# Turning and routing the last row tile before its norm, with its norm and two mask products on GpSimd

## The chip, the cores and the metric

The kernel runs on one core of one Trainium2 chip. The metric is the device time of one execution in microseconds, the median over the runs. Every number in this document comes from a run or from one profiled execution on that chip.

## The reference, cut to what matters

One inference step of a one-layer encoder: norm, input projection, two mixers of attention, output projection with the residual, and then a mixture of experts on the normed rows. All of it is float32. What the change touches is the step between the residual and the experts:

```python
def _rmsnorm(x, g):
    y = xf * lax.rsqrt(jnp.mean(xf * xf, axis=-1, keepdims=True) + RMS_EPS)
    return (y * g.astype(jnp.float32)).astype(x.dtype)
...
    x = x + jnp.einsum('nle,ed->nld', jnp.concatenate([oa, ob], axis=-1), w_out)
    return x + _hier_moe(_rmsnorm(x, norm2), w_rg, b_rg, w_re, b_re, w_gate, w_up, w_down)
...
    g_logits = jnp.einsum('td,dg->tg', t, w_rg) + b_rg        # 4 groups, the best one is taken
    e_logits = jnp.einsum('td,gde->tge', t, w_re) + b_re      # 8 experts per group, the best two
    ...
    out = out + jnp.matmul(silu(t @ w_gate) * (t @ w_up) * gate, w_down)   # over 32 experts
```

There are 1024 prompt rows and 32 sample rows of width 1024. The root of the norm is one number per row and the gain `norm2` one number per column, so the logits may be made from the un-normed rows with the gain in the router's matrix, and multiplied by the root afterwards.

## The kernel before, in words

The five engines and the DMA queues each run their own list of instructions, in the order in which the code writes them, and wait for each other on semaphores. Rows go in nine tiles of 128; the tile places are processed in the order 0 to 6, then the sample tile (`SAMPLE`, 7), then the last prompt tile (`LAST`, 8). Stage A (to about 280 us) projects and norms, stage B (to about 590 us) is attention, with the output projection of earlier tiles woven in. Between about 590 and 636 us lies the turn-over to the experts, and from 635.72 us to the end the expert stage: 24 steps of 128 row slots (`gate_up`, `down`, `hidden_t` on TensorE), whose weights stream through a ring of seven buffers.

The turn-over, by engine:

- **TensorE** makes the output projection of the last tile in two halves of 512 columns (`last_out(0)`, `last_out(1)`, one matmul pair per 128-row chunk, line 1775), then fills time with matmuls nobody reads (`keep_busy`, line 1460), turns the normed rows of the last tile (`turn_h2`, 1632), makes the router's logits (`router`, 1642), turns them back (`turn_logits`, 1650), and multiplies one-hot masks into the table that gives each expert slot its row and weight (`in_row`, `in_block`, line 1803 for the seven early tiles, 1814 for the two late ones). `positions` (1781) counts, per expert, the rows ahead of each row. Then `keep_busy(20)`, a small matmul (1874), the turning of the gathered rows (`rows_t`, 1826) and `gate_up(0)` (1843).
- **VectorE** adds the residual (`residual`, 1155), norms (`norm_row`, 1178), makes the masks (`row_masks` 1324, `block_masks` 1328 to 1330), copies PSUM, and runs the choice of group and experts as a long chain of small instructions (`choose_group` to `find_slots`, lines 1250 to 1317), for tiles 0 to 6 (`EARLY`) and then for the two late tiles. `s_slot` says that the slot table stands (1364, 1365).
- **ScalarE** squares and takes the root (`squares_out`, 977, `rstd`, 736 and 737), copies PSUM, and for the last tile issues two stores on its own DMA queue: the residual rows to `y` (980) and, once VectorE has normed them, the normed rows to `h_rows` (984).
- **GpSimd** has nothing to do in the turn-over until `s_slot`; then it issues the indirect DMAs that gather each expert step's rows from `h_rows` (658) and, later, add the result to `y` (669). The first gather also waits until the last tile's `h_rows` store has landed (`s_h2o`).
- **SyncE's queue** loads the experts' weights (`load_expert`, 582): experts 1 to 4 from about 589 us on, expert 5 when `last_out` is done, because it goes where `w_out` lay, and expert 6 when VectorE has finished its routing work (`s_free`, behind the first gathered rows).

The order of these pieces is written out by hand. In the listing below, `norm_row(LAST)` is the part that the change takes from VectorE.

Of the kernel before, what the change touches and what calls it, by code (L numbers as in the profile page):

```python
# [22 lines left out]
ALU = mybir.AluOpType  # L23
# [3 lines left out]
D = 1024  # L27
P = 128
# [84 lines left out]
def build(nc, d, o):  # L113
    ctx = ExitStack()
    with ctx:
# [27 lines left out]
        ss26, rs26 = place(26), place(26)  # L143
        negm = place(2 * 16).rearrange("p (b c) -> p b c", b=2)
# [223 lines left out]
        s_gx = sem("group_shifted")  # L368
        s_gxe = sem("group_exp")
        s_v12 = sem("top2_difference")  # L370
# [130 lines left out]
        def _(sp_):  # L501
# [66 lines left out]
            for dst, name in ((c_valid, "valid"), (c_far, "far"), (c_token, "token"), (c_part, "part"), (tri, "tri"),  # L568
                              (ones, "ones")):
                sp_.dma_start(dst, d[name]).then_inc(s_rload, 16)  # L570
# [53 lines left out]
        def _(pool):  # L624
# [25 lines left out]
            nc.gpsimd.tensor_tensor(sum_r, ident[:, 0:NR], ident[:, HD:HD + NR], ALU.add).then_inc(s_rm, 1)  # L650
            pool.wait_ge(s_rv, NT)
# [3 lines left out]
            pool.wait_ge(s_slot, 1)  # L655
# [32 lines left out]
            chain = Chain(pool, s_pool)  # L688
# [29 lines left out]
        def _(act):  # L718
# [232 lines left out]
            def choice_exps(n):  # L951

                t0, t1 = ((0, EARLY), (EARLY, NT))[n]
                act.wait_ge(s_gx, n + 1)
                nc.scalar.activation(gex[:, t0:t1], gex[:, t0:t1], ACT.Exp).then_inc(s_gxe, 1)

            def second_exps(n):

                t0, t1 = ((0, EARLY), (EARLY, NT))[n]
                act.wait_ge(s_v12, n + 1)  # L960
# [10 lines left out]
            for r in range(2):  # L971
# [4 lines left out]
            act.wait_ge(s_x2, 2 * NT)  # L976
            chain.link(nc.scalar.activation(turned[SAMPLE % 2].rearrange("p k c -> p (k c)"), row[:, LAST], ACT.Square, scale=D ** -0.5,
                                            accum_out=ss2))
            rstd(rs2, ss2).then_inc(s_s2, 1)
            act.dma_start(o["y"][TILE[LAST] * P:(TILE[LAST] + 1) * P, :], row[:, LAST]).then_inc(s_x2o, 16)  # L980
            act.wait_ge(s_t2, 2 * LAST + 1)
            nc.scalar.activation(turned[LAST % 2][:, 0:4], bank(6).rearrange("p (g c) -> p g c", g=4), ACT.Copy).then_inc(s_h2a, 1)
            act.wait_ge(s_h2, NT)
# [55 lines left out]
        def _(dve):  # L1039
# [128 lines left out]
            def logits_out(t):  # L1168
                dve.wait_ge(s_lg, t + 1)
                made = bank(6, 256, 256 + NR) if t == LAST else logits_ps  # L1170
                nc.vector.tensor_tensor(logits[:, t], made, rbias, ALU.add).then_inc(s_rv, 1)
# [69 lines left out]
            dve.wait_ge(s_rload, 16 * 10)  # L1241
# [32 lines left out]
            def choose_second(t0, t1):  # L1274
                v1_, eq_, idx_, oh1_, m2_, v2_, oh2_, e12_ = (x[:, t0:t1] for x in (v1, eq, idx2, oh1, m2, v2, oh2, e12))
                top_one(m2_, v2_, eq_, idx_, oh2_, c_iota.unsqueeze(1).broadcast_to([P, t1 - t0, NE]), NE)
                tt_(e12_, v2_, v1_, ALU.subtract).then_inc(s_v12, 1)
# [67 lines left out]
            find_slots(0, EARLY)  # L1345
            residual(LAST, 1, 7)
            row_masks(0, 2 * EARLY, in_row)
            norm_row(LAST)
            dve.wait_ge(s_h2o[SAMPLE % 2], 16 * (SAMPLE // 2 + 1))
# [666 lines left out]
```

## Time and profile before

| what | value |
|---|---|
| median of 3 runs | 931.97 us |
| lowest and highest | 931.42 and 932.86 us |
| the profiled execution's own time | 931.08 us |
| its span in the profile | 929.3 us |
| TensorE busy, share of the span | 97% |
| VectorE, ScalarE, GpSimd busy | 39%, 33%, 9% |
| mean granted TensorE clock | 0.996 |
| HBM read and written | 147.10 and 24.41 MB |

The span is the time from the first to the last instruction of the profiled execution; some 1.8 us lie around it. TensorE's share says that it is nearly always at work, but it also counts `keep_busy`, so it doesn't tell which stretch is waiting. That is read from the chain of waits and from the engines' instructions in order of time.

### The profile page before, as it was taken

How to read it: one execution, taken by the hardware profiler on the slowest of the kernel's cores; microseconds unless marked ns; L12 is line 12 of the kernel's file. 1: busy time of each engine (PE TensorE's matmuls, PEld its weight loads, DVE VectorE, ACT ScalarE, POOL GpSimd, SP SyncE). 2: the span in 40 equal slices, each digit the busy share in tenths (PEclk: the TensorE clock that was granted, in tenths of full speed). 3: DMA queues.
4: the chain of work that ended last, by engine and by line, in shares of the span. 5: the costliest groups of instructions: out<-in, count | busy, mean ns of one | idle time of the engine just before them, and what ended most of it. 6: DMA issues, size and time to landing. Idle time of an engine off the chain costs nothing.

```text
span 929.3 us, 15306 instructions
## 1 busy us (share of the span) xinstructions
PE 905.0 (97%) x6005; PEld 466.6 (50%) x6005; DVE 357.8 (39%) x964; ACT 305.4 (33%) x875; POOL 86.6 (9%) x72
## 2 busy tenths in 40 slices
PE   9999999999999899999999999999999999999996
PEld 5545545554447556566666655575333333333333
DVE  0126333234455554656556445774111111111130
ACT  2112221221516665756656556311111111111110
POOL 1000000000020000000000000002222222222111
PEclk9999999999999999999999999999999999999998
DMA  9313110110138201201101041797999999999942
GB/s 357 153 45 120 46 45 0 45 45 4 43 113 324 71 23 46 69 24 47 53 17 69 24 182 68 285 417 286 389 385 388 390 388 391 388 390 381 385 148 42
DMA packets 35156, 164.62 MB, mean 177 GB/s; under 512 B 7888, under 2 KB 9968, under 8 KB 22288
## 3 DMA queue, kind: packets, MB, share of 16 engines
q1 hardware_dynamic: 25632, 143.31, 38.7%
q0 software_dynamic: 6912, 17.32, 7.5%
q10 hardware_dynamic: 2544, 3.05, 1.0%
q8 instruction: 47, 0.77, 0.4%
q14 instruction: 21, 0.17, 0.1%
HBM read 147.10 MB, written 24.41 MB: 185 GB/s over the span
## 4 chain that ended last, share of the span: by engine, by line
PE 93%; DVE 3%; issue 1%; ACT 1%; DMA 1%; DVEq 0%; ACTq 0%
PE ps L1468 20%; PE ps L1843 18%; PE ps L1677 10%; PE ps L1861 9%; PE ps L1486 7%; PE ps L1613 6%; PE ps L1579 5%; PE ps L1593 5%; PE ps L1826 3%; PE ps L1775 2%; PE ps L1527 1%; PE ps L1642 1%; PE ps L1502 1%; PE ps L1695 1%; DVE arena L1201 1%
## 5 line engine op out<-in xcount | busy, mean ns | idle before, releaser
L1468 PE MATMUL ps<-arena 128*128 128x512 f32 (+1 forms) x480 | 186.9, 549 | 0.0
L1843 PE MATMUL ps<-arena 128*32 128x512 f32 x1536 | 170.3, 593 | 0.8 <-ACT arena L992 0.8
L1468 PEld LDWEIGHTS ps<-arena 128*128 128x128 f32 x480 | 90.3, 189 | 92.3 <-issue 89.6
L1677 PE MATMUL ps<-arena 128*128 128x512 f32 x224 | 114.1, 594 | 0.2 <-DVE arena L1155 0.2
L1843 PEld LDWEIGHTS ps<-arena 128*32 128x32 f32 x1536 | 47.3, 109 | 105.4 <-issue 104.3
L876 ACT ACTIVATE arena<-arena 128x256 f32<-128x256 f32 (+6 forms) x144 | 83.0, 577 | 17.5 <-DVE arena L1201 16.6
L1861 PE MATMUL ps<-arena 128*32 128x512 f32 x768 | 87.0, 592 | 0.6 <-ACT arena L1015 0.6
L1120 DVE COPY arena<-ps 128x256 f32<-128x256 f32 (+2 forms) x108 | 46.7, 433 | 97.5 <-PE ps L1593 96.8
L1201 DVE CUSTOM_DVE_ANT_0 arena<-ps,arena 128x256 f32<-128x256 f32 (+6 forms) x144 | 75.0, 540 | 1.4 <-PE ps L1579 1.1
L1416 DVE SCALAR_TENSOR_TENSOR arena<-ps,arena 128x256 f32<-128x256 f32 x24 | 11.6, 485 | 160.2 <-ACT arena L1009 160.2
L1593 PEld LDWEIGHTS ps<-arena 128*128 128x128 f32 (+1 forms) x400 | 44.3, 138 | 48.7 <-issue 35.4
L1593 PE MATMUL ps<-arena 128*128 128x128 f32 (+1 forms) x400 | 64.4, 280 | 3.1 <-ACT arena L861 1.4
L1486 PE MATMUL ps<-arena 128*128 128x512 f32 (+1 forms) x160 | 62.3, 550 | 0.0
L1057 DVE TENSOR_TENSOR arena<-arena 128x640 f32<-128x640 f32 (+1 forms) x18 | 20.6, 1143 | 106.8 <-ACT arena L773 56.6
L658 POOL DMA_INDIRECT arena<-h_rows,arena x24 | 25.1, 1045 | 364.7 <-DVE arena L1365 347.0
L1009 ACT ACTIVATE arena<-ps 128x256 f32<-128x256 f32 x24 | 9.3, 385 | 150.5 <-PE ps L1843 150.5
L669 POOL DMA_INDIRECT out_y<-arena x24 | 38.0, 1583 | 210.2 <-issue 152.1
L1613 PEld LDWEIGHTS ps<-arena 128*64 128x64 f32 (+1 forms) x800 | 42.9, 136 | 26.8 <-issue 17.2
L1613 PE MATMUL ps<-arena 128*64 128x128 f32 (+1 forms) x800 | 53.7, 278 | 2.0 <-DVE arena L1120 2.0
L775 ACT ACTIVATE arena<-ps,arena 128x512 f32<-128x512 f32 (+1 forms) x28 | 19.3, 689 | 109.1 <-PE ps L1468 108.1
L861 ACT ACTIVATE arena<-ps 128x256 f32<-128x256 f32 (+1 forms) x92 | 32.4, 352 | 67.2 <-PE ps L1593 67.0
L1861 PEld LDWEIGHTS ps<-arena 128*32 128x32 f32 x768 | 25.1, 109 | 57.6 <-issue 56.8
(175 smaller groups left out, 929.9 us busy)
## 6 DMA issues: line engine op xcount, KB each, us to landing
arena<-in_wexp SPq DMA_DIRECT2D x92, 1024.0 KB, 22.3
arena<-in_x SPq DMA_DIRECT2D x18, 512.0 KB, 4.4
arena<-in_w_in SPq DMA_DIRECT2D x3, 2048.0 KB, 24.0
arena<-in_xT SPq DMA_DIRECT2D x9, 512.0 KB, 3.6
arena<-in_w_out SPq DMA_DIRECT2D x1, 4096.0 KB, 14.5
out_y<-arena SPq DMA_DIRECT2D x8, 512.0 KB, 2.6
h_rows<-arena SPq DMA_DIRECT2D x8, 512.0 KB, 3.0
arena<-in_wexp SPq DMA_DIRECT2D x8, 512.0 KB, 20.6
```

The source lines that it names most:

```text
L669: pool.indirect_dma_start(out=o["y"], out_offset=bass.IndirectOffsetOnAxis(ap=slot_token[:, s:s + 1], axis=0), in_=yb[:, (s + 1) % 2], in_ ...
L876: nc.scalar.activation(sp[:, i, 0:width], sp[:, i, 0:width], ACT.Exp, scale=-1.0, bias=shift, accum_out=psum_e[:, t % 2, c:c + 1]).then_in ...
L1120: ins = nc.vector.tensor_copy(pt_of(m, r)[:, 0:full * P], bank(4, 0, full * P))
L1201: nc.vector.tensor_tensor_reduce(out=sp[:, i, 0:width], in0=ps[:, at:at + width], in1=add, scale=-1.0, scalar=nsinks[:, h:h + 1] if m == 0 ...
L1468: ins = mm(bank(Z_BANK[c], 0, CHUNK[c]), xt[:, j, k, :], w_in[:, a:a + CHUNK[c]], start=(k == 0), stop=(k == KD - 1))
L1486: ins = mm(bank((Z_BANK, SECOND_BANK)[j][c], 0, CHUNK[c]), xt[:, j, k, :], w_in[:, a:a + CHUNK[c]], start=(k == 0), stop=(k == KD - 1))
L1579: ins = mm(ps[:, at:at + step], q, kt[:, col:col + step], start=True, stop=True)
L1593: ins = nc.tensor.transpose(bank(b, at * P, at * P + P)[0:n], sp[:, 2 * m + r, c:c + n], ident)
L1613: ins = mm(pv_ps[r * HD:(r + 1) * HD, m * P:m * P + P], kv, pt_of(m, r)[0:n, i * P:i * P + P], start=(i == 0), stop=(i == len(tiles) - 1), ...
L1677: ins = mm(bank(6), turned[t % 2][:, c], w_out[:, c, 512 * n:512 * n + 512], start=(c == 0), stop=(c == KD - 1))
L1843: ins = mm(bank(s % 2)[u:u + UNIT], xgt[:, s % 2, k, u:u + UNIT], stored(expert_of(s, q), k * 512), start=(k == 0), stop=(k == KD - 1), ti ...
L1861: ins = mm(bank(5 + n)[u:u + UNIT], hdt[:, s % 2, f, u:u + UNIT], stored(expert_of(s, q), a), start=(f == 0), stop=(f == 1), tile_position ...
```

## The change

1. Column gains go into the router's matrix: `g2t` (new input, 128 x 8, loaded on SyncE's queue with the routing constants) is multiplied into `wr` on GpSimd once the sample tile has been routed.
2. The last tile's rows are turned straight from the residual (`turn_last`), un-normed: chunks 0 to 3 after the first residual half, within `last_out(1)`, chunks 4 to 7 after the second half, into banks 7 and 3, copied out by ScalarE and VectorE side by side. The router runs in two halves as well. `keep_busy(17)` goes; four short ones stay.
3. VectorE multiplies the logits by the root (`logits_out`). The squares are summed in halves on ScalarE.
4. GpSimd makes the normed rows (`row * g2`, then `* rs2`) that are stored to `h_rows`, and the two products of the early block masks (`in_block`). VectorE keeps the comparison `hot_block` and `row_masks`, and makes both before the second residual half.
5. `last_out(1)` is cut at other chunks, so that `positions(0, EARLY)` comes two chunks earlier. `s_slot` counts one more.

```diff
 ss26, rs26 = place(26), place(26)
+g2t = ss26[:, 0:KD]
 negm = place(2 * 16).rearrange("p (b c) -> p b c", b=2)
...
     for dst, name in ((c_valid, "valid"), (c_far, "far"), (c_token, "token"), (c_part, "part"), (tri, "tri"),
-                      (ones, "ones")):
+                      (ones, "ones"), (g2t, "g2t")):
         sp_.dma_start(dst, d[name]).then_inc(s_rload, 16)
...
     nc.gpsimd.tensor_tensor(sum_r, ident[:, 0:NR], ident[:, HD:HD + NR], ALU.add).then_inc(s_rm, 1)
+    pool.wait_ge(s_rload, 16 * 11)
+    for r in range(2):
+        pool.wait_ge(s_r[r], SAMPLE + 1)
+    nc.gpsimd.tensor_tensor(wr, wr, g2t.unsqueeze(2).broadcast_to([P, KD, NR]), ALU.mult).then_inc(s_rm, 1)
+    pool.wait_ge(s_h2o[SAMPLE % 2], 16 * (SAMPLE // 2 + 1))
+    pool.wait_ge(s_slot, 1)
+    chain = Chain(pool, s_pool)
+    def over_steps(x):
+        return x.rearrange("p t k -> p (t k)")[:, 0:2 * EARLY].unsqueeze(2).broadcast_to([P, 2 * EARLY, NSTEP])
+    nc.gpsimd.tensor_tensor(in_block[:, :, 0], hot_block, over_steps(c_token), ALU.mult)
+    nc.gpsimd.tensor_tensor(in_block[:, :, 1], hot_block, over_steps(w12), ALU.mult).then_inc(s_inb, 1)
+    pool.wait_ge(s_x2, 2 * NT)
+    pool.wait_ge(s_h2o[LAST % 2], 16 * (LAST // 2))
+    chain.link(nc.gpsimd.tensor_tensor(h2[:, LAST % 2], row[:, LAST], g2, ALU.mult))
+    pool.wait_ge(s_s2, NT)
+    nc.gpsimd.tensor_scalar(h2[:, LAST % 2], h2[:, LAST % 2], rs2, None, ALU.mult).then_inc(s_h2, 1)
     pool.wait_ge(s_rv, NT)
     pool.wait_ge(s_h2o[0], 16 * 5)
     pool.wait_ge(s_h2o[1], 16 * 4)
     row_bound = pool.to_reg(ROWS - 1)
-    pool.wait_ge(s_slot, 1)
+    pool.wait_ge(s_slot, 2)
...
         t0, t1 = ((0, EARLY), (EARLY, NT))[n]
-        act.wait_ge(s_gx, n + 1)
+        act.wait_ge(s_gx, 2 * n + 1)
         nc.scalar.activation(gex[:, t0:t1], gex[:, t0:t1], ACT.Exp).then_inc(s_gxe, 1)
     def second_exps(n):
         t0, t1 = ((0, EARLY), (EARLY, NT))[n]
-        act.wait_ge(s_v12, n + 1)
+        act.wait_ge(s_gx, 2 * n + 2)
         nc.scalar.activation(e12[:, t0:t1], e12[:, t0:t1], ACT.Exp).then_inc(s_v12e, 1)
...
     second_exps(0)
-    act.wait_ge(s_x2, 2 * NT)
-    chain.link(nc.scalar.activation(turned[SAMPLE % 2].rearrange("p k c -> p (k c)"), row[:, LAST], ACT.Square, scale=D ** -0.5,
-                                    accum_out=ss2))
-    rstd(rs2, ss2).then_inc(s_s2, 1)
-    act.dma_start(o["y"][TILE[LAST] * P:(TILE[LAST] + 1) * P, :], row[:, LAST]).then_inc(s_x2o, 16)
+    spare = turned[SAMPLE % 2].rearrange("p k c -> p (k c)")
+    act.wait_ge(s_x2, 2 * LAST + 1)
+    chain.link(nc.scalar.activation(spare[:, 0:512], row[:, LAST, 0:512], ACT.Square, scale=D ** -0.5, accum_out=sso[:, 0:1]))
+    chain.link(nc.scalar.activation(rsx[:, 0:1], sso[:, 0:1], ACT.Identity, bias=eps))
     act.wait_ge(s_t2, 2 * LAST + 1)
     nc.scalar.activation(turned[LAST % 2][:, 0:4], bank(6).rearrange("p (g c) -> p g c", g=4), ACT.Copy).then_inc(s_h2a, 1)
+    act.wait_ge(s_t2, 2 * NT)
+    nc.scalar.activation(turned[LAST % 2][:, 4:6], bank(7, 0, 2 * P).rearrange("p (g c) -> p g c", g=2), ACT.Copy).then_inc(s_h2a, 1)
+    chain.link(nc.scalar.activation(spare[:, 512:D], row[:, LAST, 512:D], ACT.Square, scale=D ** -0.5, accum_out=sso[:, 1:2]))
+    chain.link(nc.scalar.activation(rs2, sso[:, 1:2], ACT.Ln, bias=rsx[:, 0:1]))
+    nc.scalar.activation(rs2, rs2, ACT.Exp, scale=-0.5).then_inc(s_s2, 1)
+    act.dma_start(o["y"][TILE[LAST] * P:(TILE[LAST] + 1) * P, :], row[:, LAST]).then_inc(s_x2o, 16)
     act.wait_ge(s_h2, NT)
...
         dve.wait_ge(s_lg, t + 1)
-        made = bank(6, 256, 256 + NR) if t == LAST else logits_ps
-        nc.vector.tensor_tensor(logits[:, t], made, rbias, ALU.add).then_inc(s_rv, 1)
+        if t == LAST:
+            dve.wait_ge(s_s2, NT)
+            nc.vector.scalar_tensor_tensor(logits[:, t], bank(6, 256, 256 + NR), rs2, rbias, ALU.mult, ALU.add).then_inc(s_rv, 1)
+            return
+        nc.vector.tensor_tensor(logits[:, t], logits_ps, rbias, ALU.add).then_inc(s_rv, 1)
...
         top_one(m2_, v2_, eq_, idx_, oh2_, c_iota.unsqueeze(1).broadcast_to([P, t1 - t0, NE]), NE)
-        tt_(e12_, v2_, v1_, ALU.subtract).then_inc(s_v12, 1)
+        tt_(e12_, v2_, v1_, ALU.subtract).then_inc(s_gx, 1)
...
     find_slots(0, EARLY)
+    tt_(hot_block, pairs(slotbf, 0, 2 * EARLY, NSTEP), c_block.unsqueeze(1).broadcast_to([P, 2 * EARLY, NSTEP]),
+        ALU.is_equal).then_inc(s_slot, 1)
+    row_masks(0, 2 * EARLY, in_row).then_inc(s_in, 1)
     residual(LAST, 1, 7)
-    row_masks(0, 2 * EARLY, in_row)
-    norm_row(LAST)
-    dve.wait_ge(s_h2o[SAMPLE % 2], 16 * (SAMPLE // 2 + 1))
-    block_masks(0, 2 * EARLY, in_block, hot_block, s_in)
     dve.wait_ge(s_t2, 2 * NT)
-    nc.vector.tensor_copy(turned[LAST % 2][:, 4:8], bank(7).rearrange("p (g c) -> p g c", g=4)).then_inc(s_h2v, 1)
+    nc.vector.tensor_copy(turned[LAST % 2][:, 6:8], bank(3, 0, 2 * P).rearrange("p (g c) -> p g c", g=2)).then_inc(s_h2v, 1)
     logits_t_out(LAST)
...
-    def router(t):
-        pe.wait_ge(s_h2a, 2 * t + (1 if t == LAST else 2))
+    def router(t, c0=0, c1=KD):
+        pe.wait_ge(s_h2a, 2 * t + (1 if c1 <= 4 else 2))
         if t == LAST:
-            pe.wait_ge(s_h2v, 1)
+            pe.wait_ge(s_h2v if c0 else s_rm, 1 if c0 else 3)
         made = bank(6, 0, P) if t == LAST else router_ps
-        for c in range(KD):
+        for c in range(c0, c1):
             r = c % 2
...
     turn_logits(SAMPLE)
-    last_out(1, 0, 4)
+    def turn_last(chunks, b):
+        for i, k in enumerate(chunks):
+            ins = nc.tensor.transpose(bank(b, i * P, i * P + P), row[:, LAST, k * P:k * P + P], ident)
+        return ins
+    last_out(1, 0, 2)
     pe.wait_ge(s_mb, 1)
     positions(0, EARLY).then_inc(s_cum, 1)
-    last_out(1, 4, KD).then_inc(s_op, 1)
-    keep_busy(17)
-    pe.wait_ge(s_h2, NT)
-    for half in range(2):
-        turn_h2(LAST, half, 6 + half)
-    keep_busy(3)
-    router(LAST)
+    last_out(1, 2, 6)
+    pe.wait_ge(s_x2, 2 * LAST + 1)
+    turn_last(range(4), 6).then_inc(s_t2, 1)
+    last_out(1, 6, KD).then_inc(s_op, 1)
+    router(LAST, 0, 4)
+    keep_busy(2)
+    pe.wait_ge(s_x2, 2 * NT)
+    turn_last((4, 5), 7)
+    turn_last((6, 7), 3).then_inc(s_t2, 1)
+    keep_busy(2)
+    router(LAST, 4, KD)
     keep_busy(2)
     turn_logits(LAST)
     pe.wait_ge(s_in, 1)
+    pe.wait_ge(s_inb, 1)
     for n in range(2 * EARLY):
...
     keep_busy(20)
-    pe.wait_ge(s_slot, 2)
+    pe.wait_ge(s_slot, 3)
...
     L["g2"] = a["norm2"][0]
+    L["g2t"] = a["norm2"][0].reshape(KD, P).T
     wre = a["w_router_expert"][0].transpose(1, 2, 0).reshape(D, NE)
```

How the order moves on TensorE, between the second half of the output projection and the last `keep_busy` ahead of the experts (L1775 and L1803 are `last_out`, L1781 and L1809 `positions`, L1460 and L1488 `keep_busy`, L1642 and L1670 the router). Before:

```order
L1775 MATMUL ps<-arena 128x512 x4
L1781 MATMUL ps<-arena 128x32 x28
L1775 MATMUL ps<-arena 128x512 x4
L1460 MATMUL ps<-arena 128x128 x17
L1632 MATMUL ps<-arena 128x128 x8
L1460 MATMUL ps<-arena 128x128 x3
L1642 MATMUL ps<-arena 36x128 x8
L1460 MATMUL ps<-arena 128x128 x2
L1650 MATMUL ps<-arena 128x36
```

And now (L1819 is `turn_last`):

```order
L1803 MATMUL ps<-arena 128x512 x2
L1809 MATMUL ps<-arena 128x32 x28
L1803 MATMUL ps<-arena 128x512 x4
L1819 MATMUL ps<-arena 128x128 x4
L1803 MATMUL ps<-arena 128x512 x2
L1670 MATMUL ps<-arena 36x128 x4
L1488 MATMUL ps<-arena 128x128 x2
L1819 MATMUL ps<-arena 128x128 x4
L1488 MATMUL ps<-arena 128x128 x2
L1670 MATMUL ps<-arena 36x128 x4
L1488 MATMUL ps<-arena 128x128 x2
L1678 MATMUL ps<-arena 128x36
```

The count of positions has moved ahead by two chunks, half of the turning and half of the router have moved ahead of the second residual, and 17 filling matmuls are gone.

On VectorE, from the end of the early slots to the late choice. Before (L1155 residual, L1324 row masks, L1178 norm, L1328 to L1330 block masks, L1352 the copy of the turned rows):

```order
L1305 CAST arena<-arena 128x14
L1155 TENSOR_TENSOR arena<-ps,arena 128x512
L1324 TENSOR_TENSOR arena<-arena 128x1792
L1178 SCALAR_TENSOR_TENSOR arena<-arena 128x1024
L1328 TENSOR_TENSOR arena<-arena 128x336
L1329 TENSOR_TENSOR arena<-arena 128x14x24
L1330 TENSOR_TENSOR arena<-arena 128x14x24
L1352 COPY arena<-ps 128x512
L1165 COPY arena<-ps 36x128 x2
L1171 TENSOR_TENSOR arena<-ps,arena 128x36
```

And now:

```order
L1334 CAST arena<-arena 128x14
L1375 TENSOR_TENSOR arena<-arena 128x336
L1353 TENSOR_TENSOR arena<-arena 128x1792
L1181 TENSOR_TENSOR arena<-ps,arena 128x512
L1380 COPY arena<-ps 128x256
L1191 COPY arena<-ps 36x128 x2
L1198 SCALAR_TENSOR_TENSOR arena<-ps,arena 128x36
```

Between the residual and the logits one copy of half the width is left; the masks stand ahead of the residual.

On GpSimd, ahead of the gathers, now (L651 and L680 were there before, with nothing between them):

```order
L651 TENSOR_TENSOR arena<-arena 128x36
L655 TENSOR_TENSOR arena<-arena 128x288
L664 TENSOR_TENSOR arena<-arena 128x14x24
L665 TENSOR_TENSOR arena<-arena 128x14x24
L669 TENSOR_TENSOR arena<-arena 128x1024
L671 ISA
L671 TENSOR_SCALAR arena<-arena 128x1024
L680 DMA arena<-h_rows,arena 128x1024 x5
```

Five instructions on data stand ahead of the gathers on GpSimd: the router's gains, the two mask products and the two products of the norm.

## Rows read from the trace of the kernel before

**Rows 1.** The page: the span and the busy time of the engines.
```profile
span 929.3 us, 15306 instructions
PE 905.0 (97%) x6005; PEld 466.6 (50%) x6005; DVE 357.8 (39%) x964; ACT 305.4 (33%) x875; POOL 86.6 (9%) x72
```

**Rows 2.** Windows: stretch and length, busy us by engine, PEclk, DMA share, GB/s.
```profile
619.00:629.00 10.00, 8.74 (x96) 8.36 (x95) 7.74 (x42) 1.70 (x3) 0.00 (x0) 1.00 1.01 423
...
632.70:636.00 3.30, 1.99 (x17) 1.24 (x19) 1.01 (x5) 0.60 (x1) 0.84 (x1) 1.00 0.37 130
```

**Rows 3.** Chain that ended last, 601 to 636 us: start us, us, what.
```profile
601.73 3.51 PE ps L1775 x8
605.24 0.69 PE ps L1781 x28
605.93 3.54 PE ps L1775 x8
...
610.18 2.02 DVE arena L1324
...
615.52 1.09 PE ps L1642 x16
...
618.03 0.17 DVE arena L1250
...
629.05 4.70 DMA arena<-h_rows,arena
...
635.72 3.65 PE ps L1843 x32
```

**Rows 4.** ScalarE in order of time, 584 to 615 us: start us, us, instruction, idle before.
```profile
584.53 0.39 ACT L861 ACTIVATE arena<-ps 128x256 f32<-128x256 f32 x1 [1.05 <-PE ps L1593]
...
589.29 0.63 ACT L888 ACTIVATE arena<-arena 128x512 f32<-128x512 f32 x1 [1.46 <-DVE arena L1137]
...
611.81 0.37 ACTq L980 DMA_DIRECT2D out_y<-arena  x1
...
614.14 0.33 ACTq L984 DMA_DIRECT2D h_rows<-arena  x1
```

**Rows 5.** Line 980 (store to y), landing of its DMA; line 984 (store to h_rows) below.
```profile
DMA to landing us min/median/max: 8.0/8.0/8.0
...
DMA to landing us min/median/max: 10.8/10.8/10.8
```

**Rows 6.** Line 582 (weights), issued 609 to 612 us: expert 5's three DMAs.
```profile
DMA to landing us min/median/max: 18.3/20.4/22.4
```

**Rows 7.** Line 658 (gathers), landing, issued at 635.16, 641.14, 645.26 us, in turn.
```profile
DMA to landing us min/median/max: 4.1/4.1/4.1
...
DMA to landing us min/median/max: 7.8/7.8/7.8
...
DMA to landing us min/median/max: 10.0/10.0/10.0
```

**Rows 8.** TensorE in order of time, 628 to 634 us.
```profile
628.30 4.70 PE L1460 MATMUL ps<-arena 128*128 128x128 f32 x40
```

**Rows 9.** GpSimd and VectorE in order of time, at 72 us and at 601 to 609 us.
```profile
72.82 1.97 POOL L631 TENSOR_TENSOR arena<-arena 128x1024 f32<-128x1024 f32 x1 [5.11 <-DMA arena<-in_xT]
...
72.95 2.92 DVE L1057 TENSOR_TENSOR arena<-arena 128x1024 f32<-128x1024 f32 x1
...
601.89 0.39 DVE L1280 TENSOR_TENSOR arena<-arena 128x224 bf16<-128x224 f32 x1
...
608.59 0.17 DVE L1305 CAST arena<-arena 128x14 f32<-128x14 int32 x1
```

**Rows 10.** Groups by line and form: busy us, mean ns of one, idle before.
```profile
L1061 DVE TENSOR_TENSOR arena<-arena 128x1024 f32<-128x1024 f32 x9 | 11.0, 1227 | 9.6 <-ACT arena L737 9.6
...
L643 POOL TENSOR_TENSOR arena<-arena 128x256 f32<-128x256 f32 x8 | 5.7, 745 | 31.0 <-DMA arena<-in_bias 31.0
```

**Rows 11.** A window after TensorE's last work, columns as in rows 2.
```profile
921.60:929.00 7.40, 0.00 (x0) 0.00 (x0) 0.00 (x0) 0.00 (x0) 0.00 (x0) 0.50 0.20 37
```

More of the change, by code:

```diff
@@ L366, in build @@
         s_rv = sem("logits_copied")
-        s_gx = sem("group_shifted")
+        s_gx = sem("group_shifted_then_top2_difference")
         s_gxe = sem("group_exp")
-        s_v12 = sem("top2_difference")
+        s_inb = sem("early_block_masks_made")
         s_v12e = sem("top2_exp")
@@ L687, in _ @@
             nov = pool.value_load(ctl[0:1, NOVER:NOVER + 1], min_val=0, max_val=NOVER)
-            chain = Chain(pool, s_pool)
             with pool.If(nov > 0):
@@ L1239, in _ @@
             logits_t_out(SAMPLE - 1)
-            dve.wait_ge(s_rload, 16 * 10)
+            dve.wait_ge(s_rload, 16 * 11)
             tt_, ts_, red = nc.vector.tensor_tensor, nc.vector.tensor_scalar, nc.vector.tensor_reduce
@@ L1921 @@
 INS = ["xT", "x", "w_in", "g1", "ident", "g64", "rope", "sinks", "rbias", "ckb", "cka", "cvb", "cva", "bias", "maskb",
-       "maska", "g_o", "w_out", "g2", "wr", "steps", "block", "iota", "valid", "far", "token", "row", "part", "sum4",
+       "maska", "g_o", "w_out", "g2", "g2t", "wr", "steps", "block", "iota", "valid", "far", "token", "row", "part", "sum4",
        "tri", "ones", "wexp"]
```

## The prediction

> **What bounds the kernel now.** I start with the page: TensorE is busy for 97% of the span [rows 1], so the kernel is a row of TensorE stages, and only a stretch in which TensorE waits or fills time can give anything back. The expert stage from 635.72 us on is a fixed train of matmuls; whatever moves its first `gate_up` moves the end by as much, and nothing behind that changes here. So the question is what sets 635.72. The chain of waits answers it [rows 3]: output projection of the last tile, residual, masks, norm, turning, router, the long VectorE choice of experts, slot table, then 4.70 us of the first gather's DMA, its turning and copy, and `gate_up(0)`. The change shortens the part ahead of the choice. The windows then show a second resource in the same stretch: from 619 to 629 us the DMA engines are 1.01 busy at 423 GB/s, and 0.37 busy from 632.7 us on [rows 2]. That traffic is expert weights: expert 5's three loads, issued from 609.5 us on, land 18.3 to 22.4 us later, the last at 632.7 [rows 6]. The gather is issued at 629.05, when this backlog is almost drained.
>
> **The change, part by part.**
>
> *Output projection.* The same eight chunks; `positions` only moves. Inside now stand four turnings. Eight turnings and eight router chunks took about 1.09 us each [rows 3], so four of either are 0.55. The second half ends at 609.47 + 0.55 = 610.0. `positions` comes at 603.5 instead of 605.24; its input is ready at 602.3 [rows 9], so 1.2 us of cover are left.
>
> *Residual to choice.* Before, row masks (2.02), norm, block masks, a full copy, the router (1.09), the copy of the logits and turning them back lay between the residual's end (610.2) and the start of the choice (618.03): 7.8 us [rows 3]. Now `hot_block` and the row masks run while TensorE projects: the slots of the early tiles, done at 608.76 before [rows 9], end 1.7 us earlier, and 0.5 + 2.0 us bring VectorE to 609.5, ahead of the residual at 610.0. Residual done at 610.8; four turnings 0.55; half copies side by side, 0.39 on ScalarE [rows 4]; half a router 0.55; from router to choice 1.44 as before (618.03 less 616.61) [rows 3]; with hand-overs the choice starts near 614.0. Gain 4.0 us. The root is ready in time: before, the whole square, the root and the issue of `y` took 1.6 us, from 610.2 to 611.81 [rows 4]. Now ScalarE copies first (0.39), and half a square is left, which took 0.63 us elsewhere [rows 4], so I take 0.4 off the 1.6; with hand-overs the root stands at 613.3.
>
> *Port.* VectorE and GpSimd disturb each other. At 72.95 us a VectorE product of two SBUF operands took 2.92 us beside a GpSimd product that had begun at 72.82 and took 1.97 [rows 9]; alone that form takes 1.23 [rows 10]. It ended 1.1 us after GpSimd's, so it waited for it. GpSimd at 256 elements takes 0.745 us [rows 10], at 1024 1.97; the two mask products of 336 are between, about 0.87 each. The row masks start before them, so I take 0 for that collision; its other end is the whole 1.7 us, which would put the residual at 611.2. `* rs2` starts at 613.3 beside the first products of the choice. No row shows its form; I bound it by 0 and the 1.97 of the two-operand product, so the choice loses 0 to 1.3, and I take 0.5. The slot table would then let the gather go at 629.05 - 3.5 = 625.5 us. The early `wr` product (288 elements, 0.8 us at 594.6) can delay the early choice by up to that, within the 1.2 us above. `g2t` is one small load on SyncE's queue in stage B, ahead of any wait that matters: nothing.
>
> *The store.* The gather waits for the normed rows of the last tile in `h_rows` as well. Before, `y` was issued at 611.81 and `h_rows` at 614.14 [rows 4], landing 8.0 and 10.8 us later, at 619.8 and 624.9 [rows 5], 4 us ahead of need. Now the root is later: `y` goes at 613.4, the rows are ready at 613.3 + 1.9 = 615.2, `h_rows` goes at 615.3. Both use one queue, so `h_rows` follows `y`: 613.4 + 8.0 + 5.1 = 626.5; by its own 10.8 it would be 626.1. **The store, no longer the slot table, releases the gather, near 626.8.** The 4.0 us have become 2.25.
>
> *The gather.* 629.05 gave 4.7 us to landing. One issued in quiet (635.16) took 4.1; those issued into weight traffic (641.14, 645.26) took 7.8 and 10.0 [rows 7]. At 626.8 the DMA engines are full for 5.9 us more [rows 2, 6]. Bounds: 4.1 and 10.0, landing at 630.9 to 636.8. Since the traffic ends at 632.7 whatever the gather does, the upper end can't be reached; I take it nearest to the 7.8 row, shortened by the drained end, 6.6 us: landing 633.4 against 633.75. Gain 0.35 us. **So the chain gains 4 us, and the gather's own DMA eats nearly all.** The Trainium skill (DMA: Bandwidth & Descriptors, Anatomy of one DMA) puts a GpSimd-issued DMA at 2.0 us plus its bytes over 436 GB/s, 3.2 us for these 512 KB; by it the landing would be 630.0. Every row here is above that figure.
>
> The sum: 931.08 - 0.35 = 930.7 for the profiled execution. The median of the runs is 0.9 above that execution, so on its scale 931.6.
>
> **The rivals.**
>
> *A, the gather stays short.* If a gather issued 2.25 us earlier still takes 4.7, `gate_up(0)` starts 2.25 earlier: 929.7 on the median's scale; with the 4.1 of a quiet queue, 929.1. For it: 629.05 was issued with 3.6 us of weights still to land and took only 4.7. Against it: every gather that met full traffic took 7.8 or more. By the Trainium skill's rule cited above it would be a gain of 3.75 us and 928.2; I give that far end 0.03 of this rival's 0.18.
>
> *B, the clock (slower).* `keep_busy(20)` starts right after the last masks and runs for 4.70 us, to 633.0 [rows 8]; TensorE then has one small matmul and the eight turnings until 635.72, 2.7 us. Now this block starts with the slot table, 3.5 us earlier, and ends near 629.5, but `gate_up(0)` stays near 635.4: a gap of 5.9 us, broken by the same. The granted clock was 1.00 through every stretch before, and 0.50 once TensorE had nothing to do at the end [rows 11]. If it falls in the gap, the first matmuls run at 1.2 instead of 2.4 GHz: `gate_up(0)`, 3.65 us [rows 3], costs up to 3.65 more, and no less than nothing. Half of that less the 0.35 gained gives 933.1, the whole 934.9. It decides from the point at which the gap without work grows past what the chip tolerates, which no row here shows. The Trainium skill (TensorE: Matmul & The Clock Gate, HAM oscillation) names just this pattern, bursts of matmuls parted by a wait for DMA that start again on the low clock; by it this rival would be likelier than I make it.
>
> *C, the store is later.* Should `* rs2` or the residual come over 2.3 us late, the gather is issued after 629.05 and each further microsecond counts in full. The mask products' whole 1.7 us, an end of the bound above, don't reach that. 1 us more: 932.6. Small chance.
>
> *D, GpSimd delays the choice by more.* The store decides first, so this costs nothing before another 1.2 us.
>
> **How the numbers follow.** A difference of 0.2% (1.9 us) is about what a measurement of this kernel can tell from no change. Forecast, the two effects nearly cancel: 0.52. A: 0.18. B: 0.26, of which some two thirds costs more than 1.9 us. C and others: 0.04. The forecast, the third of B below 0.2% and most of C are "same"; some of A ends just within it, and I allow some for a cover that I overlook on either side. Faster 0.19, same 0.58, slower 0.23. The range leaves out the far end of A and the upper quarter of B: 929.6 to 934.0. The forecast's own range is 930.6 to 932.4.
>
> **What would show it.** In the changed profile: choice of the late tiles starting near 614; `y` and `h_rows` issued at 613.4 and 615.3; the first gather issued near 626.8, released by the store's DMA and not by VectorE, with 6 to 7 us to landing; `gate_up(0)` near 635.4. A TensorE gap of some 4 us ahead of the turning, with PEclk 1.00 if I am right and below 1 there if B is. The forecast is wrong if the gather is issued before 626, if it lands within 5 us, or if any window from 630 to 645 us shows a lower clock.

## The result and the profile after

The changed kernel takes 934.48 us (median of 11 runs, 933.24 to 939.62); the kernel before, run beside it on the same chip, 931.42 us (11 runs, 930.56 to 932.89). The ratio is 1.0037, with a 95% interval of 1.0023 to 1.0052: slower by 0.2 to 0.5%. The forecast was 931.6 us in a range of 929.6 to 934.0, with 0.23 on slower. The median lies outside the range, on the side of rival B, the clock.

The page of the changed kernel, against [rows 1] (its own time 935.64 us, against 931.08):

```profile
span 933.8 us, 15257 instructions
PE 905.5 (97%) x5973; PEld 463.0 (50%) x5973; DVE 356.3 (38%) x961; ACT 306.6 (33%) x879; POOL 95.7 (10%) x77
```

GpSimd's five new instructions are there (77 for 72), and TensorE has 32 matmuls fewer but the same busy time: something made the rest longer. The span grew by 4.5 us. Laid beside the trace of before, 1.36 us of it come at one place that the change does not touch, in this execution:

```profile
312.00:316.00 4.00, 3.99 (x29) 2.78 (x27) 1.52 (x5) 2.54 (x9) 0.00 (x0) 0.57 0.04 16
```

(windows of after, columns as in rows 2.) PEclk is 0.57 on average there, and 1.00 in the profiled execution before. Of the six variants of the changed kernel below, two show the same drop in their profiled execution and four do not, so it is not there in every execution. None of the five profiled executions of the kernel before and its variants shows it; whether the change makes it more frequent is not shown. **Of every time of this trace behind 316 us, 1.36 us is taken off when it is set beside a forecast.** About 3.1 us of the span are left, which is also the difference between the medians. They are found where the experts begin. TensorE in order of time (start us, us, instruction, idle before it), against [rows 3, 8]:

```profile
626.58 4.70 PE L1488 MATMUL ps<-arena 128*128 128x128 f32 x40
631.21 0.38 PE L1912 MATMUL ps<-arena 128*1 128x128 f32 x2
635.21 1.09 PE L1864 MATMUL ps<-arena 128*128 128x128 f32 x8 [3.63 <-DMA arena<-h_rows,arena]
637.13 6.58 PE L1881 MATMUL ps<-arena 128*32 128x512 f32 x32 [0.83 <-ACT arena L1018]
643.64 1.09 PE L1864 MATMUL ps<-arena 128*128 128x128 f32 x8
644.67 3.65 PE L1881 MATMUL ps<-arena 128*32 128x512 f32 x32
```

`gate_up(0)` starts at 637.13, which is 635.77 on the scale of before, 0.05 us later than its 635.72. It then takes 6.58 us in place of 3.65: 2.93 us more. The second one takes 3.65 again. The windows say why:

```profile
630.00:636.00 6.00, 2.37 (x21) 1.96 (x20) 0.43 (x2) 0.00 (x0) 0.77 (x1) 1.00 0.70 285
636.00:638.00 2.00, 1.17 (x9) 0.33 (x11) 1.55 (x6) 0.60 (x1) 0.99 (x1) 0.57 0.00 0
638.00:640.00 2.00, 2.00 (x16) 0.64 (x12) 1.79 (x7) 0.00 (x0) 0.00 (x0) 0.50 0.58 170
640.00:642.00 2.00, 2.00 (x12) 0.45 (x8) 0.85 (x6) 0.00 (x0) 0.00 (x0) 0.50 0.03 10
642.00:646.00 4.00, 4.00 (x35) 1.52 (x31) 0.69 (x1) 0.60 (x1) 0.51 (x1) 0.86 0.99 360
```

The granted clock goes to 0.50 (1.2 in place of 2.4 GHz; the rows from 638 to 642 us) after a stretch in which TensorE did little (the 3.63 us wait for the gather, the eight turnings), just as the first expert's matmuls start, and comes back within the last row. That is rival B, with its mark, "any window from 630 to 645 us shows a lower clock". It is not this execution alone: the mean granted clock over the whole span lies between 0.988 and 0.992 in all 11 executions of the changed kernel, and it was 0.996 in the profiled one before.

The part ahead of that moved as forecast. The start of the choice is the third row here (VectorE), and the slot table the last:

```profile
614.26 0.59 DVE L1191 COPY arena<-ps 36x128 f32<-36x128 f32 x2 [0.89 <-PE ps L1670]
615.36 0.26 DVE L1198 SCALAR_TENSOR_TENSOR arena<-ps,arena 128x36 f32<-128x36 f32 x1 [0.50 <-PE ps L1678]
615.65 0.16 DVE L1279 TENSOR_REDUCE arena<-arena 128x2 f32<-128x8 f32 x1
...
616.65 0.17 DVE L1292 TENSOR_TENSOR arena<-arena 128x8 f32<-128x8 f32 x1
616.73 0.84 DVE L1293 TENSOR_SCALAR arena<-arena 128x8 f32<-128x8 f32 x1
...
626.95 0.17 DVE L1393 COPY arena<-ps 128x24 f32<-128x24 f32 x1
```

GpSimd in order of time:

```profile
609.08 2.40 POOL L664 TENSOR_TENSOR arena<-arena 128x336 f32<-128x336 f32 x1 [12.33 <-DVE arena L1375]
611.44 0.75 POOL L665 TENSOR_TENSOR arena<-arena 128x336 f32<-128x336 f32 x1
612.15 2.35 POOL L669 TENSOR_TENSOR arena<-arena 128x1024 f32<-128x1024 f32 x1
614.68 2.86 POOL L671 TENSOR_SCALAR arena<-arena 128x1024 f32<-128x1024 f32 x1 [0.18 <-POOL arena L669]
628.21 1.25 POOL L680 DMA_INDIRECT arena<-h_rows,arena  x1 [10.67 <-issue]
```

And the two stores with the gathers, from the list of DMA issues of 611 to 635 us (the last figure is us to landing; two gathers are issued there, and the first took 7.0):

```profile
out_y<-arena ACTq DMA_DIRECT2D x1, 512.0 KB, 7.9
h_rows<-arena ACTq DMA_DIRECT2D x1, 512.0 KB, 9.7
arena<-h_rows,arena POOLq DMA_INDIRECT x2, 6.8
```

The slot table is copied by 627.12 and the gather goes at 628.21, so it waits for the store. `h_rows` was issued at 617.57 and landed 9.7 us later, at 627.27; 0.94 us lie between that landing and the gather's issue.

### The profile page after: what moved, and what is told of

Its sections match the earlier page's. It is cut to its first block and busy times, and to the rows that moved or that the text cites. A ratio compares the mean times of both kernels' runs of the same rounds, so it can differ in the third digit from the quotient of the medians.

```text
span 933.8 us, 15257 instructions
## 1 busy us (share of the span) xinstructions
PE 905.5 (97%) x5973; PEld 463.0 (50%) x5973; DVE 356.3 (38%) x961; ACT 306.6 (33%) x879; POOL 95.7 (10%) x77
## 5 line engine op out<-in xcount | busy, mean ns | idle before, releaser
L1881 PE MATMUL ps<-arena 128*32 128x512 f32 x1536 | 173.2, 602 | 0.8 <-ACT arena L1018 0.8
L1899 PE MATMUL ps<-arena 128*32 128x512 f32 x768 | 87.0, 592 | 0.6 <-ACT arena L1041 0.6
L1607 PE MATMUL ps<-arena 64*128 64x256 f32 (+4 forms) x384 | 53.2, 405 | 1.2 <-DVE arena L1230 1.2
```

Source lines behind the costliest of these rows:

```text
L1607: ins = mm(ps[:, at:at + step], q, kt[:, col:col + step], start=True, stop=True)
L1881: ins = mm(bank(s % 2)[u:u + UNIT], xgt[:, s % 2, k, u:u + UNIT], stored(expert_of(s, q), k * 512), start=(k == 0), stop=(k == KD - 1), ti ...
L1899: ins = mm(bank(5 + n)[u:u + UNIT], hdt[:, s % 2, f, u:u + UNIT], stored(expert_of(s, q), a), start=(f == 0), stop=(f == 1), tile_position ...
```

## The experiments

Two questions were open: is the lower clock the whole loss and is its cause the gap, and what would the earlier choice be worth if neither clock nor gather took it. Ten kernels ran, in three sets; each set had its own runs of the kernel before (medians 932.09, 932.05 and 932.07 us).

**1. Fill the gap.** The changed kernel with more filling matmuls ahead of the slot table's turning, all of them spent while TensorE waits for the gather.

```diff
-            keep_busy(20)
+            keep_busy(36)
```

> The changed kernel with the last block of filling matmuls ahead of the experts longer, 36 instead of 20 (8.5 instead of 4.7 us), so that it ends about when the first gather lands. Theory 1, the clock: the whole slowdown is gate_up(0) on the low clock after a gap of TensorE; with the gap filled gate_up(0) takes 3.65 us again instead of 6.58, the granted clock is 1.00 from 630 to 650 us, and the time falls by about 3 us, to that of the kernel before within 0.5 us. Theory 2, the work moved to GpSimd or the later store costs the time: nothing changes, still about 3 us over the kernel before.

Measured: 931.14 us (930.93 to 932.57), ratio 0.9991 (0.9982 to 1.0). Its TensorE in order of time:

```profile
625.12 8.27 PE L1488 MATMUL ps<-arena 128*128 128x128 f32 x72
...
633.63 1.09 PE L1864 MATMUL ps<-arena 128*128 128x128 f32 x8
635.55 3.65 PE L1881 MATMUL ps<-arena 128*32 128x512 f32 x32 [0.83 <-ACT arena L1018]
```

and the windows, with PEclk 1.00 where it had been 0.50:

```profile
636.00:638.00 2.00, 2.00 (x24) 0.77 (x20) 1.83 (x6) 0.00 (x0) 0.00 (x0) 1.00 0.53 139
638.00:640.00 2.00, 2.00 (x20) 1.01 (x12) 1.21 (x8) 0.00 (x0) 0.00 (x0) 1.00 0.10 41
```

Thirty-two matmuls more, and the kernel is 3.3 us faster. With the clock kept, the change is no longer slower: 0.95 us below the kernel before, more than the 0.5 us of the expectation, with an interval that just reaches no difference. The start of `gate_up(0)` accounts for 0.17 us of it (635.55 against 635.72). The rest goes with executions of the kernel before that lost the clock somewhere. Of its 33 executions in this set, the 10 with a mean granted clock of 0.996 or more have a median of 930.96 us, and the other 23 one of 932.16. With 36 rounds, 7 of 11 are at 0.996 or more, with a median of 931.06. Like against like, the change with the clock kept gains nothing that these runs can tell. Over the three sets, 29 of the 73 executions of the kernel before have a mean clock of 0.994 or less (median 932.4 us) and 25 one of 0.996 or more (930.9); its profiled execution was of the second kind, so no trace shows where the others lose it.

**2. Open the gap in the kernel before.** None of the change, only fewer filling matmuls.

```diff
-            keep_busy(20)
+            keep_busy(4)
```

> The kernel before with that block shorter, 4 instead of 20, and nothing else of the change: the gap ahead of the turning of the gathered rows starts 3.8 us earlier, as in the changed kernel. Theory 1, the clock: gate_up(0) on the low clock in most runs, 2 to 3.5 us slower than the kernel before, with none of the change in it. Theory 2: no difference, within 0.5 us.

Measured: 934.69 us (933.31 to 935.34; one of the 11 runs, at 1882 us, is outside that and unexplained), ratio 1.0022 (1.0013 to 1.0031). TensorE:

```profile
628.43 1.12 PE L1460 MATMUL ps<-arena 128*128 128x128 f32 x8
632.36 0.59 PE L1874 MATMUL ps<-arena 128*1 128x128 f32 x2 [2.81 <-DVE arena L1379]
634.56 1.97 PE L1826 MATMUL ps<-arena 128*128 128x128 f32 x8 [1.61 <-DMA arena<-h_rows,arena]
637.36 5.83 PE L1843 MATMUL ps<-arena 128*32 128x512 f32 x32 [0.83 <-ACT arena L992]
```

The turnings (1.97 for 1.09) and `gate_up(0)` (5.83 for 3.65) run on the lower clock, 3.06 us more in all. The first gather also took 5.3 us here for 4.7, which delays the turnings by some 0.6 us more. The gap alone, without any of the change, does what the change did.

**3. A gap between the two.** The changed kernel with `keep_busy(28)`.

> The changed kernel with 28 rounds of filling matmuls ahead of the choice of slots in place of 20: about 1.9 us more of them, so that some 1.7 us of the gap ahead of the first expert's products are left. Clock theory: the granted clock does not fall, and the time is within 0.5 us of that with 36 rounds (931.1 us, kernel before 932.1). Rival: any gap costs in proportion to its length; then the time lies midway between that of 20 rounds and that of 36, some 1.5 to 2 us above the latter.

Measured: 931.84 us (930.39 to 935.66), ratio 1.0001 (0.999 to 1.0013). In its profiled execution the clock did fall, for a shorter time:

```profile
634.00:636.00 2.00, 1.17 (x12) 0.94 (x15) 0.95 (x4) 0.60 (x1) 0.79 (x1) 0.84 0.02 6
636.00:638.00 2.00, 2.00 (x12) 0.46 (x8) 1.86 (x6) 0.00 (x0) 0.20 (x1) 0.50 0.49 121
638.00:640.00 2.00, 2.00 (x20) 0.63 (x16) 1.39 (x9) 0.00 (x0) 0.00 (x0) 0.81 0.19 68
```

```profile
635.77 5.10 PE L1881 MATMUL ps<-arena 128*32 128x512 f32 x32 [0.83 <-ACT arena L1018]
```

`gate_up(0)` took 1.45 us more. The expectation missed twice: the clock was to stay (it fell in the profiled execution), and the median was to be within 0.5 us of that with 36 (it is 0.7 above, which the scatter of the two sets of runs does not settle). The rival, a cost in proportion to the gap, missed as well: it wanted 1.5 to 2 us more. The twelve runs lie widely apart. Five are at 930.4 to 930.8 us, at or below the best of the runs with 36, and three at 934.0 to 935.7, where the runs with 20 are. The mean clocks go with it: 0.992 and 0.993 for the three, 0.994 to 0.997 for the five. That is what one would see if this gap brings the clock down in some executions and not in others; only one was profiled, so the share is not shown. Experiment 9 has a profiled execution with nearly the same gap in which the clock stayed, the third row of the table.

The profiled executions beside each other (us). The gap is from the end of the filling matmuls to `gate_up(0)`; one small matmul row and the turnings break it each time. The low stretch is added up from the windows. The gaps of 3.7 and 3.8 us hardly differ, and one of these executions kept the clock while the other lost it.

| kernel | filling ends | `gate_up(0)` starts | gap | PEclk 0.50 for | `gate_up(0)` takes |
|---|---|---|---|---|---|
| changed, 36 | 633.39 | 635.55 | 2.2 | 0 | 3.65 |
| before, 20 | 633.00 | 635.72 | 2.7 | 0 | 3.65 |
| changed, loads parted (experiment 9) | 631.50 | 635.17 | 3.7 | 0 | 3.65 |
| changed, 28 | 631.98 | 635.77 | 3.8 | 3.4 | 5.10 |
| changed, 20 | 631.28 | 637.13 | 5.9 | 6.8 | 6.58 |
| before, 4 | 629.55 | 637.36 | 7.8 | 10.2 | 5.83 |

**4. Keep expert 5's weights away from the gather.** Now the other half of the forecast: the earlier choice gains 4 us, and weight traffic takes it. SyncE holds expert 5's three loads (3 MB) until the first gather has landed.

```diff
+            sp_.wait_ge(s_g[0], 16)
             load_expert(5)
```

> The changed kernel with expert 5's weights (3 MB) loaded only once the first gather has landed; expert 5 is needed in step 3, some 30 us later. Theory 1 says of the gather that it takes 7.0 us to landing because it meets weight traffic: then it takes 4.1 to 4.7 us here, the store may land 1 to 2 us earlier too, gate_up(0) starts 2.3 to 4 us earlier, the gap of TensorE shrinks to 1 to 2 us and the clock stays: 4 to 6 us faster than the changed kernel, 1 to 3 us faster than the kernel before. Rival: the gather's 7.0 us are its own (issued late on its queue behind the stores, or its landing is slow anyway): landing 6 to 7 us, no gain, the clock falls as before.

Measured in the changed kernel: 930.51 us (928.99 to 933.85), ratio 0.9987 (0.9976 to 0.9998), the fastest of all kernels here. From the windows, from TensorE's order of time, and the first two gathers' landing:

```profile
619.00:629.00 10.00, 8.01 (x90) 7.63 (x89) 7.81 (x45) 1.49 (x2) 2.26 (x2) 1.00 0.54 207
```

```profile
625.52 4.70 PE L1489 MATMUL ps<-arena 128*128 128x128 f32 x40
630.15 0.38 PE L1913 MATMUL ps<-arena 128*1 128x128 f32 x2
630.68 1.09 PE L1865 MATMUL ps<-arena 128*128 128x128 f32 x8 [0.15 <-DMA arena<-h_rows,arena]
632.60 3.65 PE L1882 MATMUL ps<-arena 128*32 128x512 f32 x32 [0.83 <-ACT arena L1019]
...
642.01 1.09 PE L1865 MATMUL ps<-arena 128*128 128x128 f32 x8 [1.17 <-DMA arena<-h_rows,arena]
```

```profile
DMA to landing us min/median/max: 4.3/4.4/4.4
```

The DMA engines are half busy ahead of the gather (0.54 for 1.02), it lands in 4.3 us, and `gate_up(0)` starts 3.1 us earlier than before. The same filling matmuls now leave 2.4 us, and the clock stays. Both effects are gone with one line. What comes back: the held loads meet the third gather, which takes 9.9 us, and TensorE waits 1.17 us for it.

**5. The same line in the kernel before**, as a control.

> Control for the one above: the kernel before with the same later load of expert 5. The gather took 4.7 us there against 4.1 of one in quiet, so 0.4 to 0.7 us faster if traffic is what it pays for, 0 if not; never the 1 to 3 us of the changed kernel, since here the slot table, not the DMA, releases the gather.

Measured: 932.82 us (931.4 to 934.24), ratio 1.0009 (1.0 to 1.0019). `gate_up(0)` starts at 635.56 and the third gather makes TensorE wait 0.85 us. The expectation of 0.4 to 0.7 us faster missed: the first gather did land in 4.4 us for 4.7, and the third one took that back. The order of the loads is thus worth nothing by itself; with it in both kernels the change is worth 2.3 us (932.82 against 930.51).

**6 and 7. Hold the loads until the third gather has landed** (`wait_ge(s_g[0], 32)`), to take the 1.17 us away as well, in the changed kernel and in the one before.

> The changed kernel with expert 5's weights loaded only once the gathers of steps 0 and 2 have both landed. With the load behind the first gather alone, gate_up(0) started 3.4 us earlier than in the kernel before, but the third gather then took 9.9 us and TensorE waited 1.2 us for it in step 1, and the median fell by 1.6 us only. If weight traffic is what gathers pay for: both of them take 4.1 to 4.5 us, no wait of TensorE for a gather, 2.5 to 3.5 us faster than the kernel before. If what was lost there has another cause (the weights of a later expert coming late): a wait for weights shows in steps 3 to 5, and the time is no better than 930.5.

> Control: the kernel before with the same later load. Its first gather is released by the slot table at 629.05 and already takes only 4.7 us, so at most 0.3 to 0.6 us faster than the kernel before. The difference between this one and the one above is then what the change is worth when neither the clock nor the weight traffic takes it: about 3 us by the 3.4 us seen at gate_up(0).

Measured: 933.89 us (932.85 to 935.21), ratio 1.0026 (1.0014 to 1.0037), and 937.92 us (936.36 to 938.48), ratio 1.0063 (1.0049 to 1.0077). TensorE's waits for weights behind 640 us, the first row of the changed kernel, the second of the one before:

```profile
PE ps L1900 <- DMA arena<-in_wexp: 3.6, 1, 3.6
```

```profile
PE ps L1862 <- DMA arena<-in_wexp: 5.5, 2, 3.4
```

TensorE waits for none of the gathers now, but the weights of a late expert come too late, at 861 us in the changed kernel and at 864 and 903 us in the one before. That is the rival of the first expectation; the control, expected to be 0.3 to 0.6 us faster, came out 5.9 us slower. DMA time left unused early is missing 230 to 270 us later. In the changed kernel the wait of 3.6 us also brings the clock down: the matmuls behind it take 5.34 us for 3.65. The two together are 5.3 us, against the 3.3 by which `gate_up(0)` starts earlier (633.80 less 1.36, against 635.72; this profiled execution has the drop at 312 us too). In the kernel before the clock stays at 1.00 through its waits of 3.42 and 2.06 us; its profiled execution lost 1.1 us to a lower clock at 620 us instead.

**8. The mask products back on VectorE.** On top of 6, to see whether they are what slows GpSimd's norm.

```diff
-            nc.gpsimd.tensor_tensor(in_block[:, :, 0], hot_block, over_steps(c_token), ALU.mult)
-            nc.gpsimd.tensor_tensor(in_block[:, :, 1], hot_block, over_steps(w12), ALU.mult).then_inc(s_inb, 1)
...
+            tt_(in_block[:, :, 0], hot_block, pairs(c_token, 0, 2 * EARLY, NSTEP), ALU.mult)
+            tt_(in_block[:, :, 1], hot_block, pairs(w12, 0, 2 * EARLY, NSTEP), ALU.mult).then_inc(s_inb, 1)
```

> The kernel of the first of these with the two products of the early block masks back on VectorE, behind the row masks and ahead of the second residual. VectorE then reaches the residual 0.6 us late (0.5 + 0.5 + 0.5 + 2.0 us of masks from 607.1 on, TensorE done at 609.9), so the choice starts 0.4 to 0.8 us later. GpSimd's first product, which took 2.40 us beside the row masks, is gone; row times gain, 2.35 us behind the others, should take 1.9 alone, the normed rows stand 0.3 to 1 us earlier. By the port theory the product with the root still takes 2.9 us, since it runs beside the choice; if it was slow for another reason it changes. In all 0.3 to 0.8 us slower than the first of these.

Measured: 934.37 us (933.08 to 935.16), ratio 1.0026 (1.0016 to 1.0036), not to be told from 6 with 8 and 7 runs. GpSimd:

```profile
611.15 2.35 POOL L668 TENSOR_TENSOR arena<-arena 128x1024 f32<-128x1024 f32 x1 [15.79 <-DVE arena L1180]
613.61 2.86 POOL L670 TENSOR_SCALAR arena<-arena 128x1024 f32<-128x1024 f32 x1
```

The two products of the norm take 2.35 and 2.86 us all the same, where 1.9 was expected of the first. So the masks are not what makes them long. What does is not shown: `row * g2` is of the form that took 1.90 us on average in stage A, and `* rs2` runs beside VectorE's choice here as well, so this run does not part its own price from a disturbance.

**9 and 10. Part the loads**: part 0 of expert 5 at once, part 1 after the first gather, part 2 after the third.

```diff
-            load_expert(5)
+            load_expert(5, (0,))
+            sp_.wait_ge(s_g[0], 16)
+            load_expert(5, (1,))
+            sp_.wait_ge(s_g[0], 32)
+            load_expert(5, (2,))
```

> The changed kernel with the loads of expert 5 parted: part 0 is issued at once as before, part 1 after the first row gather has landed, part 2 after the third. Theory (the gather's 7.0 us are traffic of these loads, and the weight stream had no room for the whole of expert 5 being late): the first gather lands 4.1 to 4.7 us after its issue, the matmul of gate_up(0) starts 3.0 to 3.4 us earlier than in the changed kernel, TensorE waits for no gather and no weights, the granted clock stays at 1.00, and the kernel is 2.5 to 3.4 us faster than the kernel before. Rival: part 0 alone is still in flight when the gather goes out, so it takes 5 to 7 us and the gain is 0 to 2 us. Second rival: the weight stream is late after all, with a wait of 1 to 3 us for weights in a late step, and that much of the gain is gone.

> Control: the kernel before with the same parting of the loads of expert 5. Theory: the earlier gather of the kernel before is released later, so part 1 and part 2 go out some 3 us later than in the changed kernel with the same edit; between 0.4 us faster and 1.5 us slower than the kernel before. The difference of about 3 us between this run and the changed kernel with the same edit is then what the change is worth once neither clock nor gather traffic takes it.

Measured: 932.37 us (929.8 to 934.8), ratio 1.0001 (0.999 to 1.0012), and 936.36 us (933.65 to 936.97), ratio 1.0044 (1.0031 to 1.0057). In the changed kernel the first two gathers land in 4.5 and 4.8 us, the clock stays at `gate_up(0)`, and the weights are late:

```profile
PE ps L1903 <- DMA arena<-in_wexp: 3.7, 2, 2.8
```

That is the second rival of the expectation. The control came out 4.3 us slower, where at most 1.5 was expected. Its gathers are issued 1.6 to 1.8 us later than those of the changed kernel (with the 1.36 us of the drop at 312 us taken off), not 3, and its `gate_up(0)` starts at 635.37, 0.35 us earlier than in the kernel before. The loss lies behind that. TensorE at the last wait for weights, the changed kernel above, the one before below:

```profile
901.48 3.65 PE L1903 MATMUL ps<-arena 128*32 128x512 f32 x32 [2.85 <-DMA arena<-in_wexp]
```

```profile
900.67 5.34 PE L1865 MATMUL ps<-arena 128*32 128x512 f32 x32 [2.88 <-DMA arena<-in_wexp]
```

After a wait of the same length the clock fell in one of these executions (PEclk 0.63 from 900 to 904 us) and stayed at 1.00 in the other. In the control, 2.88 us of waiting and 1.69 of low clock, less 0.35, are 4.2 us. So part of what late weights cost in experiments 6 to 10 is the clock again.

## Why the prediction was wrong, point by point

- **What bounds the kernel** held: the end moved by what `gate_up(0)` lost, 0.05 us in its start and 2.93 in its length.
- **Residual to choice** held nearly: forecast 614.0, measured 614.3 (615.65 less 1.36). The slot table then came 3.1 us earlier (its copy at 625.59, against 628.68), where the forecast had 3.5: the choice began 3.7 us earlier in place of 4.0, and lost 0.67 in place of 0.5.
- **Port** held in sum, off in its terms. The first mask product took 2.40 us, not 0.87, and VectorE's row masks kept their 2.02: of the two, GpSimd's was the one that took longer. `row * g2` took 2.35 for the 1.97 of [rows 9], and `* rs2` 2.86, where I had bounded its form by the two-operand product's 1.97. The choice lost 0.67 us (0.84 for 0.17 in L1293) against 0.5.
- **The store** held: it releases the gather, issued at 626.85 against 626.8. Three errors cancelled in that, which was luck: `h_rows` was issued 0.9 us later than forecast (616.2, after the longer products of the norm), it landed in 9.7 us, 1.5 sooner than the 11.2 that my sum gave it, and from its landing to the gather 0.94 us passed where I had 0.3.
- **The gather** held: 7.0 us to landing against 6.6, so `gate_up(0)` gained nothing where I had 0.35. Experiment 4 shows the cause, traffic of expert 5's weights: 4.3 us with the DMA engines half free. Rival A is excluded. The Trainium skill's sum (DMA: Bandwidth & Descriptors, Anatomy of one DMA) comes to an estimate of 3.2 us; the 4.3 us of experiment 4 are above it.
- **The step that failed is the cost of the gap behind `keep_busy(20)`, which the forecast put at nothing.** The sum carried `gate_up(0)` at its 3.65 us through a gap of 5.9 us, on the ground that the clock had been 1.00 through every stretch before. But the longest such gap in the trace of before was 2.7 us; nothing in it spoke for 5.9. It was also one execution, and of the kind that keeps the clock (experiment 1). I had worked out the gap (5.85 measured) and its price (0 to 3.65; 2.93 measured) as rival B, and gave it 0.26 against 0.52 for the forecast. Experiments 1 and 2 show the cause: take the gap away and the loss goes, make the gap in the kernel before and the loss comes. The Trainium skill (TensorE: Matmul & The Clock Gate, HAM oscillation) describes bursts of matmuls that start again on the low clock after a wait for DMA. The trace agrees (PEclk 0.50, 6.58 us for 3.65). By that page rival B was the likelier one.
- **Its price was taken too low by the way.** 933.1 and 934.9 subtract the 0.35 us of the gather from 931.6, which holds it already; rival B is 933.4 for half the price and 935.3 for the whole. The measured 934.48 is between them, and a range up to 934.0 left out about two thirds of the stretch between them, where I had spoken of the upper quarter of B.

With the measured terms the sum nearly closes. For the profiled executions it is 931.08 + 1.36 + 0.05 + 2.93 = 935.42, against 935.64. For the medians, 931.42 + 0.05 + 2.93 = 934.40, against 934.48; that this is closer is in part luck, since the runs of the kernel before hold executions that lost the clock elsewhere (experiment 1), which this sum leaves out.

## What to carry to other kernels

An earlier step pays only if what stands behind it can use it: here 3.1 us of an earlier slot table became 2.2 us of an earlier gather, because a store was late next, and weight traffic took those 2.2 in the gather's landing. Where filling matmuls keep the clock over a wait, they are sized to that wait; whoever moves their start must size them again, from the end of the filling to the next real matmul, and a gap longer than any in the trace of before is not free because the shorter ones were. Of two loads on one set of DMA engines, the one that the chain waits for goes first, but only as far as the stream behind has time to spare: one line that let the gather pass made the change worth 2.3 us, and holding the loads longer made TensorE wait 2.9 to 5.5 us for weights at the far end, with the clock lost there in three of five profiled executions. And a median over all executions of a kernel can mix those that kept the clock with those that lost it: the granted clock of each execution is looked at before a difference of 1 us is explained.

## What the runs showed of the hardware that I had not expected

- GpSimd's product of a tensor with a root per partition (128x1024, f32) took 2.86 us in all seven profiled executions of the changed kernel and its variants, more than its product of two tensors of that size just ahead (2.35) or in stage A (1.90). It always ran beside VectorE's choice, so its price alone is not shown.
- VectorE and GpSimd do not disturb each other evenly. In the rows above, the mask product on GpSimd that began 0.2 us behind VectorE's row masks took 2.40 us, the next one of the same form 0.75. Beside `* rs2` (614.68 to 617.54), VectorE's small two-operand instructions kept 0.17 us, and only L1293, a TENSOR_SCALAR, took 0.84 and ended at 617.57, with GpSimd's instruction; in experiment 8 the same pair ended 0.03 us apart. The Trainium skill (GPSIMD Engine Reference, 1. Specifications) says that GpSimd's SBUF interfaces are shared with VectorE and contend with VectorE instructions in a 2-port mode or with two SBUF inputs. The mask product agrees; the 0.17 us of the two-operand instructions beside `* rs2` do not.
- The granted clock also fell where nothing had been changed, as in the row at 312 us; it cost 1.36 us of that execution. In the 4 us ahead of it TensorE had been busy for 2.26 us only, in short groups of matmuls, but it had been so in the kernel before, which kept the clock. The changed kernel, then the kernel before:

```profile
308.00:312.00 4.00, 2.26 (x18) 1.77 (x17) 2.88 (x12) 3.42 (x13) 0.00 (x0) 1.00 0.71 255
```

```profile
308.00:312.00 4.00, 2.25 (x17) 1.77 (x16) 2.93 (x12) 3.48 (x13) 0.00 (x0) 1.00 0.82 263
```

What brings it down there in one execution and not in the next stays open, as it does for the gaps of 3.7 and 3.8 us and for the two waits of 2.85 and 2.88 us.
